# Where the first token block of a hybrid decoder step is normalised: before the transposes instead of after them

## Chip, cores and metric

One core of a Trainium2 chip runs the whole program. The metric is the time of one execution in microseconds (us), the median of several runs.

## What is computed

One decoder layer for 1024 prompt tokens and 8 sample tokens (1032 in all) of width 1024: a half-step SwiGLU, a mixer (a diagonal state-space group beside a gated short convolution), a second half-step SwiGLU, and a last norm. All of it is float32. The part that matters here is the very first one:

```python
def rmsnorm(x, g):
    r = lax.rsqrt(jnp.mean(xf * xf, axis=-1, keepdims=True) + EPS)
    return (xf * r * g)
def swiglu(x, w_gate, w_up, w_down):
    return (jax.nn.silu(x @ w_gate) * (x @ w_up)) @ w_down
h = x + 0.5 * swiglu(rmsnorm(x, ffn1_norm), ffn1_w_gate, ffn1_w_up, ffn1_w_down)
```

## The kernel before

**Layout and precision.** Activations are kept transposed: 8 chunks of 128 channels on the partitions, the 1032 tokens along the free dimension, in 3 blocks of 344 columns. A float32 product is made of three matmuls in a reduced form: high part of the weights by high part of x, high by low, low by high (`product3`, L1142 to L1144, three matmuls of 128x344). A high part is a rounded copy written by ACT; a low part is what DVE gets when it subtracts the high part from the raw value. I call the three matmuls a triple. A block of tokens needs one triple for each of 8 chunks and for each of two weights, gate and up: 16 triples.

**How x comes in.** Nine token tiles (8 of 128 prompt tokens with 1024 channels, one of 8 sample tokens) are loaded by the SP queue. For each tile:
- ACT (`x_rms`, L1864 and L1866) squares and sums the rows and takes the root; for tiles 4 and 7 DVE makes the squares (`x_square`, L2512). DVE makes the reciprocal (`x_root`, L2507).
- PE transposes the tile in 8 pieces into two PSUM banks (`x_transpose`, L1294). The two banks are freed by copies into HT, the transposed x: by DVE for tiles 0, 1, 2, 7 and 8 (L2499), by ACT for tiles 3 to 6 (`x_copy`, L1876). PE can't transpose a tile before the copies of the tile before it have ended.
- PE spreads the tile's 128 reciprocals over all partitions with one small matmul (`x_spread`, L1305); ACT copies that from PSUM into R (L1694).

When R and HT are there for a whole block (tiles 0 to 2 for the first, 0 to 5 for the second), DVE multiplies HT by the norm's gain and R for each chunk (`scaled`, L2341), ACT writes the high part XH (`upper`, L1689), and DVE the low part XL (`lower`, L2347). PE's triple of gate waits for the low part of its chunk.

**What sets the order.** Each engine has one list, written out by hand, and works through it in order; semaphores tie the lists together. For PE the triples of a block stand in a fixed order: in the first block gate chunks 0 to 5 are alone, then gate and up take turns, and the last 5 are up alone. Transposes and spreads are hung behind named triples by a table whose keys are (block, 0 for gate or 1 for up, chunk), in the call of `ffn("1", ...)`. In the lists of ACT and DVE the work for one tile or chunk stands between that for others: `uppers` in ACT's list, and in DVE's a table `{chunk: work}` that is done before the low part of the chunk ahead. Weights are split in the same way: `first_up` and `first_lo` (L1886, L2518) for the first gate weights, `split_hi` and `split_lo` (L1676, L2310) for the first up weights.

**A second place.** In the state-space part, PE computes y for 4 groups of 8 (`("y", j)`): matmuls with a table T0 (L1550), then with a table CB (L1559). For j = 1 the T0 table's load adds 16 to `y_tab[1]`, the CB table's load (L1072) to `y_state[1]`; PE waits for the first ahead of the T0 matmuls, and for the second ahead of the CB matmuls.

Of the kernel before, what the change touches and what calls it, by code (L numbers as in the profile page):

```python
# [12 lines left out]
P = 128  # L13
# [349 lines left out]
def hybrid_trunk(nc, a, o):  # L363
# [11 lines left out]
    with ctx:  # L375
# [114 lines left out]
        st2 = ExitStack()  # L490
        sb("over_XHM", [P, 6, 4, TW], F32, st2)
# [186 lines left out]
        y_state = [sem(f"y_state_{j}") for j in range(2)]  # L678
# [142 lines left out]
        def x_bank(s):  # L821

            if s < 6:
                return AB[1][1 + s % 2], s - 2 if s >= 2 else None
            return AB[1][2], s - 1

# [62 lines left out]
        def _(sp):  # L889
# [249 lines left out]
        def _(pe):  # L1139
# [167 lines left out]

            def x_next(transposes, spreads):
# [11 lines left out]
            def parameters():  # L1320
# [216 lines left out]
            for j in range(WC):  # L1537
                unit = UNITS[("y", j)]
                pe.wait_ge(y_tab[j], 16 if j < 2 else 32)
# [11 lines left out]
                if j < 2:  # L1551
                    pe.wait_ge(y_state[j], 32 if j == 0 else 16)
# [115 lines left out]
        def _(act):  # L1668
# [627 lines left out]
        def _(dve):  # L2296
# [196 lines left out]
            def x_tile(s):  # L2493
                m = P if s < S8 else DEC
                for h in range(2):
                    if h == 1 and s == 2:
                        x_root(s)
# [3 lines left out]
                if s != 2:  # L2501
                    x_root(s)
# [18 lines left out]
            def x_scaled(tb, last_tile, after={}):  # L2521
                if tb == 0:
                    dve.wait_ge(gain_in, 16)
# [5 lines left out]
            x_tile(0)  # L2529
            x_tile(1)  # L2530
            x_tile(2)
# [825 lines left out]
```

## Time and profile before

| | |
|---|---|
| time, median of 3 runs | 1778.51 us (1778.49 to 1779.38) |
| the profiled execution's own time | 1777.77 us |
| its span | 1775.8 us |
| busy share of the span | PE 99%, DVE 74%, ACT 37%, POOL 36% |
| chain of work that ended last | PE 97%, DVE 2% |
| mean granted clock of PE | 0.998 |

The span is what the profiler saw from the first to the last instruction; 1.97 us lie around it. Matmuls overlap, so a row's length is not its price on PE: the price is the distance from its start to that of the next row. PEclk is the clock that the chip granted PE, 1.00 for 2.4 GHz and 0.50 for 1.2 GHz.

### The profile page before, as it was taken

What the parts mean: (1) busy time and instruction counts of PE and PEld (TensorE: products, weight loads), DVE (VectorE), ACT (ScalarE), POOL (GpSimd) and SP (SyncE); (2) the same over time, 40 slices, a digit from 0 to 9 for tenths busy, and PEclk for the clock granted to TensorE, in tenths of its full rate; (3) what the DMA queues carried; (4) which work ended last, traced back from release to release, by engine and by line L of the source; (5) the groups of instructions that cost most, each with busy time, mean ns of one, the idle gap of its engine ahead of it and who ended that gap; (6) DMA issues with size and microseconds to landing.
All of it is one profiled execution on the core that took longest, in us unless ns stands there. A gap on an engine that the chain in (4) does not pass through costs nothing.

```text
span 1775.8 us, 31747 instructions
## 1 busy us (share of the span) xinstructions
PE 1761.2 (99%) x11953; PEld 1749.0 (98%) x11953; DVE 1318.1 (74%) x2434; ACT 650.6 (37%) x1278; POOL 642.7 (36%) x669
## 2 busy tenths in 40 slices
PE   8999999999999999999999999999999999999998
PEld 7999999999999999999999999999999999999998
DVE  7658978778877876813775769977887797788766
ACT  7411333333433333533112545333333333333324
POOL 2787232332333232203995221233233322323321
PEclk9999999999999999999999999999999999999999
DMA  6142111112111111365113501111111111111112
GB/s 174 36 131 94 45 54 49 54 48 61 42 54 54 48 54 51 136 131 124 48 42 115 169 14 54 48 54 48 54 48 54 54 46 57 48 54 48 54 49 96
DMA packets 162663, 119.75 MB, mean 67 GB/s; under 512 B 10274, under 2 KB 156258, under 8 KB 162004
## 3 DMA queue, kind: packets, MB, share of 16 engines
q1 hardware_dynamic: 157028, 110.10, 21.1%
q0 software_dynamic: 864, 5.28, 0.9%
q10 hardware_dynamic: 4624, 2.36, 0.6%
q8 instruction: 99, 1.62, 0.4%
q14 instruction: 48, 0.39, 0.1%
HBM read 102.01 MB, written 15.72 MB: 66 GB/s over the span
## 4 chain that ended last, share of the span: by engine, by line
PE 97%; DVE 2%; ACT 0%; issue 0%; DVEq 0%; POOL 0%; POOLq 0%
PE bank_pair L1142 26%; PE bank_pair L1144 25%; PE bank_pair L1143 25%; PE bank_down L1142 6%; PE bank_down L1144 6%; PE bank_down L1143 6%; DVE HT L2324 1%; DVE XL L2347 1%; PE bank_pair L1559 0%; PE bank_pair L1531 0%; PE bank_pair L1655 0%; PE bank_pair L1550 0%; PE bank_pair L1252 0%; PE bank_down L1294 0%; DVE T L2341 0%; DVE S L2341 0%
## 5 line engine op out<-in xcount | busy, mean ns | idle before, releaser
L1142 PE MATMUL bank_pair<-XHM,U_hi 128*128 128x344 f32 x720 | 230.4, 320 | 0.2 <-DVE XLM L2369 0.2
L1144 PE MATMUL bank_pair<-XHM,U_lo 128*128 128x344 f32 x720 | 229.7, 319 | 0.0
L1143 PE MATMUL bank_pair<-XLM,U_hi 128*128 128x344 f32 x720 | 229.7, 319 | 0.0
L2587 DVE SCALAR_TENSOR_TENSOR HT<-bank_pair,HT 128x344 f32<-128x344 f32 x378 | 186.2, 508 | 50.9 <-PE bank_pair L1144 50.7
L3244 POOL TENSOR_TENSOR U_lo<-AST,U_hi 128x512 fp32r<-128x512 f32 x74 | 106.0, 1434 | 266.2 <-ACT U_hi L1719 266.2
L1142 PE MATMUL bank_pair<-XH,U_hi 128*128 128x344 f32 x608 | 194.1, 319 | 0.0
L1144 PE MATMUL bank_pair<-XH,U_lo 128*128 128x344 f32 x608 | 194.1, 319 | 0.0
L1143 PE MATMUL bank_pair<-XL,U_hi 128*128 128x344 f32 x608 | 194.0, 319 | 0.0
L1142 PE MATMUL bank_pair<-XH,WH 128*128 128x344 f32 x576 | 186.6, 324 | 4.4 <-DVE XL L2347 4.3
L1143 PE MATMUL bank_pair<-XL,WH 128*128 128x344 f32 x576 | 184.2, 320 | 0.0
L1144 PE MATMUL bank_pair<-XH,WL 128*128 128x344 f32 x576 | 184.2, 320 | 0.0
L3226 POOL TENSOR_TENSOR U_raw<-AST 128x512 f32<-128x512 f32 x36 | 47.8, 1328 | 353.0 <-PE bank_pair L1144 314.9
L1719 ACT ACTIVATE U_hi<-U_raw 128x512 fp32r<-128x512 f32 x224 | 139.0, 623 | 94.2 <-DMA U_raw<-in_ffn_w_up 48.5
L2587 DVE SCALAR_TENSOR_TENSOR HT<-bank_down,HT 128x344 f32<-128x344 f32 x270 | 133.8, 507 | 21.4 <-PE bank_down L1144 20.9
L1143 PE MATMUL bank_pair<-XLX,U_hi 128*128 128x344 f32 x448 | 143.4, 320 | 0.0
L1144 PE MATMUL bank_pair<-XHX,U_lo 128*128 128x344 f32 x448 | 143.1, 320 | 0.0
L1142 PE MATMUL bank_pair<-XHX,U_hi 128*128 128x344 f32 x448 | 143.1, 319 | 0.0
L2548 DVE TENSOR_TENSOR U_lo<-U_raw,U_hi 128x512 fp32r<-128x512 f32 x186 | 138.1, 744 | 0.0
L1142 PEld LDWEIGHTS bank_pair<-XHM,U_hi 128*128 128x128 f32 x720 | 135.2, 188 | 0.6 <-DVE XLM L2369 0.5
L1143 PEld LDWEIGHTS bank_pair<-XLM,U_hi 128*128 128x128 f32 x720 | 135.2, 188 | 0.0
L1144 PEld LDWEIGHTS bank_pair<-XHM,U_lo 128*128 128x128 f32 x720 | 135.2, 188 | 0.0
L1953 ACT ACTIVATE HH<-HR 128x344 fp32r<-128x344 f32 x110 | 52.3, 490 | 198.0 <-DVE HR L2638 79.1
(402 smaller groups left out, 4920.9 us busy)
## 6 DMA issues: line engine op xcount, KB each, us to landing
DQ_raw<-in_ffn_w_down SPq DMA_DIRECT2D x52, 256.0 KB, 2.9
U_raw<-in_ffn_w_gate SPq DMA_DIRECT2D x40, 256.0 KB, 3.0
AST<-in_ffn_w_gate SPq DMA_DIRECT2D x40, 256.0 KB, 3.0
U_raw<-in_ffn_w_up SPq DMA_DIRECT2D x40, 256.0 KB, 3.3
AST<-in_ffn_w_up SPq DMA_DIRECT2D x40, 256.0 KB, 2.9
RAW<-in_w_in SPq DMA_DIRECT2D x16, 512.0 KB, 4.1
DQR<-in_ffn_w_down SPq DMA_DIRECT2D x25, 256.0 KB, 2.9
X<-in_x_prompt SPq DMA_DIRECT2D x8, 512.0 KB, 8.4
```

The costliest lines, as they stand in the source:

```text
L1142: pe.matmul(out, wh, xh, start=first, stop=False, skip_group_check=onto)
L1143: pe.matmul(out, wh, xl, start=False, stop=False, skip_group_check=onto)
L1144: return pe.matmul(out, wl, xh, start=False, stop=last, skip_group_check=onto)
L1719: act.activation(UH[slot][:, :], src[:, :], ACT.Copy).then_inc(u_hi, 1)
L1953: act.activation(h_hi_of(p, form), h_raw_of(p, form), ACT.Copy).then_inc(h_high, 1)
L2324: ins = dve.tensor_tensor(ht, tile, ht, ALU.add)
L2347: dve.tensor_tensor(XL[:, c, cols(tb)], ring(i), f(XH[:, c, cols(tb)]), ALU.subtract).then_inc(xn_low, 1)
L2548: dve.tensor_tensor(UL[slot][:, :], raw[:, :], f(UH[slot][:, :]), ALU.subtract).then_inc(unit_ready[slot], 1)
L2587: dve.scalar_tensor_tensor(ht, STEP_BANKS[STEP_BANK[n]][:, 0:TW], 0.5, ht, ALU.mult, ALU.add).then_inc(pair_free, 1)
L3226: ins = pool.tensor_tensor(UR[S1][:, :], AST[0][:, :], AST[1][:, :], ALU.add)
L3244: pool.tensor_tensor(UL[slot][:, :], raw[:, :], UH[slot][:, :].bitcast(F32), ALU.subtract).then_inc(unit_ready[slot], 1)
```

## The change

DVE now multiplies token tiles 0, 1 and 2 by their reciprocals while they are still in rows (token on the partition, so that the reciprocal is one number per partition), into HR and a new tile X2S. PE transposes these scaled tiles chunk by chunk into a PSUM bank: two transposes of 128x128 and one plain matmul with the identity for the 88 columns that belong to the block (`x_chunk`). ACT writes the high part straight from that bank with the gain as its scale, and DVE the low part in one instruction: bank by gain, minus the high part. The raw tiles 0 to 2 are still transposed and copied into HT, and their reciprocals still spread: the later parts need both. Only the first block is changed in this way; the second and third are normalised as before.

The core of the diff:

```diff
+            def x_chunk(c):
+                pe.wait_ge(x_scaled, 3)
+                if c >= 2:
+                    pe.wait_ge(*low_count(0, c - 2))
+                for s, at, n in x_pieces:
+                    out, src = chunk_bank(c)[:, at:at + n], scaled_tile[s][:, c * P:(c + 1) * P]
+                    if n == P:
+                        pe.transpose(out, src, IDENT[:, :])
+                    else:
+                        pe.matmul(out, src, IDENT[:, 0:n], start=True, stop=True).then_inc(xn_tmp, 1)
...
-            x_next((0, 1), (0,))
-            x_next((2,), (1, 2))
-            ffn("1", DOWN1, 0, {(0, 0, 0): lambda: x_next((3,), ()), (0, 0, 2): lambda: x_next((4,), ()),
-                                (0, 0, 3): lambda: x_next((), (3,)), (0, 0, 4): lambda: x_next((5,), ()),
-                                (0, 0, 5): lambda: x_next((), (4,)), (0, 0, 6): lambda: x_next((), (5,)),
+            x_next((0, 1), ())
+            x_chunk(0)
+            x_chunk(1)
+            ffn("1", DOWN1, 0, {(0, 0, 0): lambda: x_behind(2, (), ()), (0, 0, 1): lambda: x_behind(3, (), (0, 1, 2)),
+                                (0, 0, 2): lambda: x_behind(4, (2,), ()), (0, 0, 3): lambda: x_behind(5, (), ()),
+                                (0, 0, 4): lambda: x_behind(6, (3,), ()), (0, 0, 5): lambda: x_behind(7, (), ()),
+                                (0, 0, 6): lambda: x_next((4,), (3,)), (0, 1, 1): lambda: x_next((5,), ()),
+                                (0, 1, 2): lambda: x_next((), (4,)), (0, 1, 4): lambda: x_next((), (5,)),
                                 (0, 1, 3): lambda: x_next((6,), ()), (0, 1, 5): lambda: x_next((7,), ()),
...
-                pe.wait_ge(y_tab[j], 16 if j < 2 else 32)
+                pe.wait_ge(y_tab[j], 16 if j == 0 else 32)
...
             def uppers(first, last):
                 for i in range(first, last):
-                    upper(0, i)
+                    if i < DC:
+                        act.wait_ge(xn_tmp, i + 1)
+                        act.activation(XH[:, i, cols(0)], chunk_bank(i), ACT.Copy, scale=GAIN[:, 0, i:i + 1]).then_inc(xn_hi, 1)
+                    else:
+                        upper(0, i)
...
             x_rms(2)
+            act.wait_ge(gain_in, 16)
+            first_up(0)
+            uppers(0, 2)
+            first_up(1)
+            uppers(2, 4)
             x_spread(0)
             x_spread(1)
             x_spread(2)
-            first_up(0)
-            uppers(0, 2)
-            first_up(1)
+            uppers(4, 5)
             x_rms(3)
-            uppers(2, 3)
+            uppers(5, 6)
             split_hi(1, 0)
+            uppers(6, 7)
             x_copy(3)
-            uppers(3, 5)
+            uppers(7, 8)
             x_rms(4)
+            x_spread(3)
             x_copy(4)
-            uppers(5, 6)
-            x_spread(3)
             x_rms(5)
             x_copy(5)
-            uppers(6, 7)
             x_spread(4)
-            uppers(7, 8)
             x_spread(5)
...
+            def x_scale(s):
+                dve.wait_ge(x_in[s], 16)
+                dve.wait_ge(rcp_x, s + 1)
+                dve.tensor_scalar(scaled_tile[s], X[:, s, :], RS[:, s:s + 1], None, ALU.mult).then_inc(x_scaled, 1)
...
+                    dve.wait_ge(xn_hi, c + 1)
+                    dve.scalar_tensor_tensor(XL[:, c, cols(0)], chunk_bank(c), GAIN[:, 0, c:c + 1], f(XH[:, c, cols(0)]),
+                                             ALU.mult, ALU.subtract).then_inc(xn_low, 1)
...
-            x_scaled(0, 2, {1: lambda: first_lo(0), 3: lambda: (x_root(3), first_lo(1)), 4: lambda: x_square(4), 5: lambda: split_lo(1, 0), 6: lambda: x_root(4),
-                            7: lambda: x_root(5)})
+            first_block({0: lambda: first_lo(0), 1: lambda: x_copies(1), 2: lambda: first_lo(1), 5: lambda: x_copies(2),
+                         6: lambda: x_root(3), 7: lambda: split_lo(1, 0)})
+            x_square(4)
+            x_root(4)
+            x_root(5)
```

The CB load of j = 1 now adds to `y_tab[1]`, so that PE waits for both tables ahead of the T0 matmuls of j = 1. The rest of the diff declares X2S and the semaphore of the scaled tiles, which takes the place of `y_state[1]`.

**PE at its first triples.** A row with XH, XL and WH or WL is one matmul of a triple, one with IDENT and X a transpose of a raw tile, one with IDENT and RS a spread. Before:

```order
L1305 MATMUL bank_pair<-IDENT,RS 128x128 [waits rcp_x]
L1305 MATMUL bank_pair<-IDENT,RS 128x128 [waits rcp_x,spread_free]
L1142 MATMUL bank_pair<-XH,WH 128x344 [waits xn_low,first_low]
L1143 MATMUL bank_pair<-XL,WH 128x344
L1144 MATMUL bank_pair<-XH,WL 128x344
L1294 MATMUL bank_down<-IDENT,X 128x128 [waits xt_free_0,x_in_3]
L1294 MATMUL bank_down<-IDENT,X 128x128 x3
L1294 MATMUL bank_down<-IDENT,X 128x128 [waits xt_free_1]
L1294 MATMUL bank_down<-IDENT,X 128x128 x3
```

Now (IDENT with HR or X2S is a chunk's piece):

```order
L1327 MATMUL bank_pair<-IDENT,HR 128x128 [waits x_scaled]
L1327 MATMUL bank_pair<-IDENT,HR 128x128
L1329 MATMUL bank_pair<-IDENT,X2S 128x88
L1327 MATMUL bank_pair<-IDENT,HR 128x128 [waits x_scaled]
L1327 MATMUL bank_pair<-IDENT,HR 128x128
L1329 MATMUL bank_pair<-IDENT,X2S 128x88
L1154 MATMUL bank_pair<-XH,WH 128x344 [waits xn_low,first_low]
L1155 MATMUL bank_pair<-XL,WH 128x344
L1156 MATMUL bank_pair<-XH,WL 128x344
L1327 MATMUL bank_pair<-IDENT,HR 128x128 [waits xn_low,x_scaled]
L1327 MATMUL bank_pair<-IDENT,HR 128x128
L1329 MATMUL bank_pair<-IDENT,X2S 128x88
```

Ahead of the first triple stand two chunks instead of two spreads, and behind it a chunk instead of a raw tile.

**PE at the spread of tile 5.** Before, it is the spread in this piece, behind the gate triple of chunk 6:

```order
L1142 MATMUL bank_pair<-XH,WH 128x344 [waits w_split_1]
L1143 MATMUL bank_pair<-XL,WH 128x344
L1144 MATMUL bank_pair<-XH,WL 128x344
L1142 MATMUL bank_pair<-XH,WH 128x344 [waits xn_low,w_split_0]
L1143 MATMUL bank_pair<-XL,WH 128x344
L1144 MATMUL bank_pair<-XH,WL 128x344
L1305 MATMUL bank_pair<-IDENT,RS 128x128 [waits rcp_x,spread_free]
L1142 MATMUL bank_pair<-XH,WH 128x344
L1143 MATMUL bank_pair<-XL,WH 128x344
L1144 MATMUL bank_pair<-XH,WL 128x344
```

Now it is the spread in this piece, behind the up triple of chunk 4, and the transposes of tile 7 follow one triple later:

```order
L1154 MATMUL bank_pair<-XH,WH 128x344
L1155 MATMUL bank_pair<-XL,WH 128x344
L1156 MATMUL bank_pair<-XH,WL 128x344
L1317 MATMUL bank_pair<-IDENT,RS 128x128 [waits rcp_x,spread_free]
L1154 MATMUL bank_pair<-XH,WH 128x344
L1155 MATMUL bank_pair<-XL,WH 128x344
L1156 MATMUL bank_pair<-XH,WL 128x344
L1306 MATMUL bank_down<-IDENT,X 128x128 [waits xt_free_0,x_in_7]
L1306 MATMUL bank_down<-IDENT,X 128x128 x3
L1306 MATMUL bank_down<-IDENT,X 128x128 [waits xt_free_1]
L1306 MATMUL bank_down<-IDENT,X 128x128 x3
```

Before, eight of the first block's 16 triples stood behind this spread; now three do.

**DVE from the first reciprocal on.** Before:

```order
L2507 RECIPROCAL RS<-RS 128x1 [waits sqrt_x]
L2499 COPY HT<-bank_down 128x4x128 [waits xt_full]
L2341 SCALAR_TENSOR_TENSOR S<-HT,GAIN,R 128x344 [waits xt_free_0,xt_free_1,spread_free,gain_in]
L2341 SCALAR_TENSOR_TENSOR S<-HT,GAIN,R 128x344
L2518 TENSOR_TENSOR WL<-RAW,WH 128x256 [waits first_high]
L2347 TENSOR_TENSOR XL<-S,XH 128x344 [waits xn_hi]
L2341 SCALAR_TENSOR_TENSOR S<-HT,GAIN,R 128x344
```

Now:

```order
L2543 RECIPROCAL RS<-RS 128x1 [waits sqrt_x]
L2560 TENSOR_SCALAR HR<-X,RS 128x1024 [waits rcp_x,x_in_0]
L2543 RECIPROCAL RS<-RS 128x1 [waits sqrt_x]
L2560 TENSOR_SCALAR HR<-X,RS 128x1024 [waits rcp_x,x_in_1]
L2543 RECIPROCAL RS<-RS 128x1 [waits sqrt_x]
L2560 TENSOR_SCALAR X2S<-X,RS 128x1024 [waits rcp_x,x_in_2]
L2554 TENSOR_TENSOR WL<-RAW,WH 128x256 [waits first_high,gain_in]
L2568 SCALAR_TENSOR_TENSOR XL<-bank_pair,GAIN,XH 128x344 [waits xn_hi]
L2533 COPY HT<-bank_down 128x4x128 [waits xt_full] x2
```

Three scalings of 128x1024 stand ahead of the first low part, and a low part is one instruction that reads PSUM.

## Rows read from the trace of the kernel before

**Rows 1.** Waits of PE over the whole run: us in total, times, longest us.

```profile
PE bank_pair L1142 <- DVE XL L2347: 4.3, 4, 2.4
```

**Rows 2.** The same view from 45 us to the end.

```profile
PE bank_down L1142 <- DVE HT L2324: 0.3, 1, 0.3
PE bank_pair L1142 <- DVE XLM L2369: 0.2, 1, 0.2
```

**Rows 3.** Busy time by stretch: us, PE, PEld, DVE, ACT, POOL, PEclk, DMA share, GB/s.

```profile
10.00:12.00 2.00, 0.01 (x1) 0.00 (x0) 1.59 (x4) 1.73 (x5) 1.32 (x3) 1.00 1.03 319
12.50:15.85 3.35, 3.35 (x14) 3.29 (x15) 3.07 (x8) 3.32 (x8) 0.00 (x0) 0.50 1.04 391
...
23.50:31.50 8.00, 7.98 (x61) 7.63 (x60) 7.00 (x16) 6.38 (x16) 3.23 (x4) 1.00 0.17 10
```

**Rows 4.** Timeline of PE in the first 32 us: start, length, line, tiles.

```profile
6.48 1.16 PE L1294 MATMUL bank_down<-IDENT,X 128*128 128x128 f32 x8 [0.37 <-DVE HT L2499]
7.47 0.39 PE L1305 MATMUL bank_pair<-IDENT,RS 128*128 128x128 f32 x2
...
12.42 0.53 PE L1142 MATMUL bank_pair<-XH,WH 128*128 128x344 f32 x1 [2.41 <-DVE XL L2347]
...
20.20 1.04 PE L1294 MATMUL bank_down<-IDENT,X 128*128 128x128 f32 x8
21.00 0.41 PE L1142 MATMUL bank_pair<-XH,WH 128*128 128x344 f32 x1
...
23.55 0.38 PE L1305 MATMUL bank_pair<-IDENT,RS 128*128 128x128 f32 x2
23.69 0.40 PE L1142 MATMUL bank_pair<-XH,WH 128*128 128x344 f32 x1
...
24.24 0.32 PE L1142 MATMUL bank_pair<-XH,WH 128*128 128x344 f32 x1
...
24.72 0.32 PE L1142 MATMUL bank_pair<-XH,WH 128*128 128x344 f32 x1
...
31.56 0.41 PE L1142 MATMUL bank_pair<-XH,WH 128*128 128x344 f32 x1
```

**Rows 5.** Timeline of DVE in the same stretch.

```profile
5.64 1.29 DVE L2499 COPY HT<-bank_down 128x512 f32<-128x512 f32 x2 [5.64 <-PE bank_down L1294]
...
15.81 1.22 DVE L2512 SCALAR_TENSOR_TENSOR JUNK<-X 128x1024 f32<-128x1024 f32 x1
16.95 0.08 DVE L2512 DVE_READ_ACCUMULATOR JUNK<-X 128x1 f32 x1
...
24.28 0.58 DVE L2341 SCALAR_TENSOR_TENSOR S<-HT,GAIN,R 128x344 f32<-128x344 f32 x1 [0.88 <-ACT R L1694]
...
30.84 0.15 DVE L2507 RECIPROCAL RS<-RS 128x1 f32<-128x1 f32 x1
```

**Rows 6.** Timeline of ACT in the same stretch.

```profile
23.97 0.28 ACT L1694 ACTIVATE R<-bank_pair 128x128 f32<-128x128 f32 x1 [1.12 <-PE bank_pair L1305]
24.14 1.06 ACT L1864 ACTIVATE JUNK<-X 128x1024 f32<-128x1024 f32 x1
...
25.52 0.48 ACT L1689 ACTIVATE XH<-S 128x344 fp32r<-128x344 f32 x1
26.30 1.09 ACT L1876 ACTIVATE HT<-bank_down 128x512 f32<-128x512 f32 x2 [0.30 <-PE bank_down L1294]
```

**Rows 7.** Groups by shape over the whole run: busy us, mean ns, idle before.

```profile
L2326 DVE SCALAR_TENSOR_TENSOR HT<-bank_down,HT 128x344 f32<-128x344 f32 x96 | 48.8, 513 | 44.6 <-PE bank_down L1144 44.4
...
L1808 ACT ACTIVATE S<-bank_pair 128x344 f32<-128x344 f32 x12 | 5.4, 456 | 14.3 <-PE bank_pair L1144 14.1
```

**Rows 8.** Timeline of SP's DMA queue at the y stage.

```profile
965.25 0.37 SPq L1072 DMA_DIRECT2D CB<-ca_scratch  x1
```

**Rows 9.** DMA issues between 965.0 and 965.5 us: KB each, us to landing.

```profile
CB<-ca_scratch SPq DMA_DIRECT2D x1, 512.0 KB, 4.3
```

**Rows 10.** Timeline of PE at the y stage.

```profile
969.06 1.89 PE L1550 MATMUL bank_pair<-U,S 128*128 128x136 f32 x14
```

More of the change, by code:

```diff
@@ L490, in hybrid_trunk @@
         st2 = ExitStack()
+        sb("over_XHL", [P, 2 * DC - 1, NT], F32, st2)
+        X2S = sb("X2S", [P, D], F32, st2)
+        st2.close()
+        st2 = ExitStack()
         sb("over_XHM", [P, 6, 4, TW], F32, st2)
@@ L677, in hybrid_trunk @@
         y_tab = [sem(f"y_tab_{j}") for j in range(WC)]
-        y_state = [sem(f"y_state_{j}") for j in range(2)]
+        y_state = [sem("y_state_0")]
+        x_scaled = sem("x_scaled")
         z_out = [sem(f"z_out_{j}") for j in range(WC)]
@@ L825, in x_bank, with chunk_bank @@
             return AB[1][2], s - 1
+        scaled_tile = [HR[:, 0, 0:D], HR[:, 1, 0:D], X2S[:, :]]
+        x_pieces = ((0, 0, P), (1, P, P), (2, 2 * P, TW - 2 * P))
+        def chunk_bank(c):
+            return AB[0][1 + c % 2][:, 0:TW]
         def low_count(k, i):
@@ L1306, in x_spread, with x_behind @@
                           ).then_inc(spread_full, 1)
+            def x_chunk(c):
[8 more added lines that the diff above has]
+                        pe.matmul(out, src, IDENT[:, 0:n], start=True, stop=True).then_inc(xn_tmp, 1)
+            def x_behind(chunk, transposes, spreads):
+                if chunk is not None:
+                    x_chunk(chunk)
+                x_next(transposes, spreads)
             def x_next(transposes, spreads):
@@ L2491, in _, with x_copies @@
             dve.wait_ge(const_done, 3)
-            def x_tile(s):
+            def x_copies(s):
                 m = P if s < S8 else DEC
                 for h in range(2):
-                    if h == 1 and s == 2:
-                        x_root(s)
                     dve.wait_ge(xt_full, 2 * s + h + 1)
@@ L2500, in x_tile @@
                                     DB[h][:, 0:4 * m].rearrange("p (c n) -> p c n", n=m)).then_inc(xt_free[h], 1)
-                if s != 2:
-                    x_root(s)
+            def x_tile(s):
+                x_copies(s)
+                x_root(s)
             def x_root(s):
@@ L2519, in first_lo, with first_block, normalise_block @@
                                   ).then_inc((first_low, w_split[0])[n], 1)
-            def x_scaled(tb, last_tile, after={}):
-                if tb == 0:
-                    dve.wait_ge(gain_in, 16)
+            def x_scale(s):
+                dve.wait_ge(x_in[s], 16)
+                dve.wait_ge(rcp_x, s + 1)
+                dve.tensor_scalar(scaled_tile[s], X[:, s, :], RS[:, s:s + 1], None, ALU.mult).then_inc(x_scaled, 1)
+            def first_block(after):
+                dve.wait_ge(gain_in, 16)
+                for c in range(DC):
+                    if c in after:
+                        after[c]()
+                    dve.wait_ge(xn_hi, c + 1)
+                    dve.scalar_tensor_tensor(XL[:, c, cols(0)], chunk_bank(c), GAIN[:, 0, c:c + 1], f(XH[:, c, cols(0)]),
+                                             ALU.mult, ALU.subtract).then_inc(xn_low, 1)
+            def normalise_block(tb, last_tile, after={}):
                 dve.wait_ge(spread_free, last_tile + 1)
@@ L2527, in x_scaled @@
                 normalised(0, tb, after)
-            x_tile(0)
-            x_tile(1)
-            x_tile(2)
-            x_scaled(0, 2, {1: lambda: first_lo(0), 3: lambda: (x_root(3), first_lo(1)), 4: lambda: x_square(4), 5: lambda: split_lo(1, 0), 6: lambda: x_root(4),
-                            7: lambda: x_root(5)})
-            x_scaled(1, 5, {9: lambda: x_square(7), 10: lambda: x_root(6), 12: lambda: x_tile(7), 14: lambda: x_tile(8)})
-            x_scaled(2, 8)
+            x_copies(0)
+            x_root(0)
+            x_scale(0)
+            x_root(1)
+            x_scale(1)
+            x_root(2)
+            x_scale(2)
+            first_block({0: lambda: first_lo(0), 1: lambda: x_copies(1), 2: lambda: first_lo(1), 5: lambda: x_copies(2),
[3 more added lines that the diff above has]
+            x_root(5)
+            normalise_block(1, 5, {9: lambda: x_square(7), 10: lambda: x_root(6), 12: lambda: x_tile(7), 14: lambda: x_tile(8)})
+            normalise_block(2, 8)
             lambda_rows()
```

6 lines of the change are left out of this document (3 added, 3 removed).

## Prediction

> **What bounds the kernel now.** I first asked where PE waits, since the chain that ended last is PE's to 97%. Over the whole run its largest wait is for the low parts of x: 4.3 us in four pieces, the longest 2.4 [rows 1]; after 45 us it waits for 0.5 us in all [rows 2]. So whatever moves PE's work in the first 40 us comes out at the end one to one: there is no later wait to take up a delay or to eat a gain. Next the stretches [rows 3]: from 10 to 12 us PE does nothing; from 12.50 to 15.85 the granted clock is 0.50, the lower of its two levels; from 23.50 to 31.50 PE is busy for 7.98 of 8.00 us. The timeline then gives the two marks on which everything hangs: the spread of tile 5 at 23.55, and the gate triple of the second block's chunk 1 at 31.56 [rows 4], 8.0 us later.
>
> **Why these two marks.** The second block's norm starts on DVE when ACT has read the spread of tile 5: spread at 23.55, ACT's copy at 23.97, DVE's first product at 24.28 [rows 4 to 6]. From there DVE has a fixed list: products and low parts, the squares of tile 7, the copies of tile 7, and its root at 30.84 [rows 5]. PE's list behind chunk 0 of that block is held by that root (spread of tile 7), and goes on at 31.56. The change leaves this list as it is, but moves the spread of tile 5 on PE from behind the gate triple of chunk 6 to behind the up triple of chunk 4. Before, PE had 8.0 us of own work to do meanwhile; now it has three triples of the first block, two of the second, two spreads and the transposes of tiles 7 and 8, some 4.3 us. So the 8.0 us can't shrink, and **the change is worth what it does to the time of that one spread**.
>
> **Prices on PE, full clock.** Eight transposes: 0.80 (20.20 to 21.00). A spread: 0.14 (23.55 to 23.69). A triple: 0.48 (24.24 to 24.72), and 0.55 when another kind of work stands ahead of it (23.69 to 24.24) [rows 4]. A chunk is two transposes, 0.20, and a plain matmul with 88 instead of a spread's 128 columns, at most 0.14: I take 0.35. At clock 0.50 all of it doubles.
>
> **Part 1, the start: three scalings ahead of the first triple.** DVE copies tile 0 from 5.64 to 6.93 and then does root, scaling, root, scaling, root, scaling. The trace has no single-source DVE row on SBUF tiles. From above I bound one scaling by the squares of the same 128x1024 tile, 1.14 (15.81 to 16.95); from below by the copy of half as many elements, 1.29 / 2 = 0.65 [rows 5]. I take 1.14, the row of the same size and memory. The Trainium skill ("VectorE: DVE Perf Modes", Mode 2×_2P) says that a float32 tensor_scalar between SBUF tiles uses both read ports and gives two elements a cycle; by that an estimate of one scaling is 0.6 us, three would save about 1.5 us, and the sum below would be 1784.3. No row here shows that mode.
>
> With a root at 0.15 [rows 5] and 0.1 for the hand-off, three rounds are 3 x 1.39 = 4.2: the first chunk starts at 11.1. Behind it: the chunk at half clock 0.70, ACT's high part 0.46 and DVE's low part 0.51 (rows of the same shape that read PSUM [rows 7]), and three hand-offs, 0.3. The first triple starts at 13.1, against 12.42 before [rows 4]: 0.7 later. The copies of tiles 1 and 2 and the two weight splits still lie on DVE, behind it.
>
> **Part 2, from the first triple to the spread of tile 5.** PE now has ahead of that spread 13 triples (6.2), chunks 2 to 7 (2.1), the transposes of tiles 2 to 6 (4.0), the spreads of tiles 0 to 4 (0.7) and about ten restarts of triples behind other work at 0.07 (0.7): 13.7 us at full clock. New in this are the chunks; the transposes of tile 2 and three spreads used to lie ahead of the first triple, where PE had time; tile 6's transposes and five triples used to lie behind the spread. On top:
> - The half clock. I let it last as long as before, 3.35 us [rows 3], from the first chunk at 11.1; 1.35 us of it fall behind the first triple and cost 0.7.
> - The spread of tile 2 shares a bank with that of tile 0 and waits until ACT has read it; ACT must first write the high part of chunk 3. Chunk's result 0.2, 0.46, copy 0.17 (23.97 to 24.14 [rows 6]) and hand-offs 0.2, less two spreads: 0.7.
> - The first up triple waits for the low part of the up weights (1.14 for 128x1024), which DVE now makes only behind low part 6. From the end of chunk 4, ACT has high part 4, tile 3's squares and root (24.14 to 25.52: 1.4 [rows 6]), high part 5, the up weights' high part (0.95: a tile of the squares' size, 1.06 less the overlap of rows) and high part 6, 3.7 with three times 0.46; then 0.5 and 1.14 on DVE and hand-offs 0.4: 5.7. PE has 4.3 of work there (chunks 5 to 7, three triples, tiles 2 and 3). Wait: 1.4.
> - Tile 5's transposes wait for ACT's copy of tile 4, half a tile at 0.5 (1.09 for two [rows 6]), which stands behind its copy of spread 3: 1.2 from that spread's result on, less one triple: 0.7.
>
> So 13.1 + 13.7 + 0.7 + 2.8 = 30.3 for the spread of tile 5, 6.8 later than before.
>
> **Part 3, the tail.** 8.0 later, at 38.3, chunk 1 of the second block: 6.8 later than 31.56. The largest new wait sits here: the transposes of tile 7 come one triple behind the spread, but need ACT's copy of tile 6, which stands behind the copy of R (0.17), tile 6's squares (1.4) and the high part of the second block's chunk 0: in before from 23.97 to 26.30 and half of 1.09 [rows 6], 2.9 us, less 0.5 for the triple, so PE stands for some 2.4.
>
> **Part 4, the rest.** At y for j = 1 PE now waits for the CB load before its T0 matmuls. It is issued at 965.25 and lands 4.3 later, at 969.55 [rows 8, 9]; PE started there at 969.06 [rows 10]. Cost 0.5. The eight products of the first block that DVE no longer makes, and the XH hand-off they cost, are in the sum by their absence. On SP's queue the load of the next up weights waits for the split that now comes some 5 us later, and the loads behind it with it; they are used after the 48 triples of all three blocks (48 x 0.48 = 23 us), and that covers it. POOL's list is not touched.
>
> **Sum.** 6.8 + 0.5 = 7.3. The profiled execution took 1777.77; with it 1785.1. The median, 1778.51, is 0.74 above that execution: **1785.8 us, 0.41% slower**.
>
> **Rivals.**
> - *The half clock lasts longer.* Before, the level fell behind 2.4 us without a matmul [rows 4]. Now PE has nothing from the end of tile 1's transposes to the first chunk, some 3.5 us, and behind it short chunks with waits between. If the stretch is twice as long, another 1.7 us of work is lost: 1787.5. The Trainium skill speaks for this: "TensorE: Matmul & The Clock Gate", Part 4, says that transposes do not count as activity in the way matmuls do, and the first block is now richer in transposes. The trace speaks against that rule: eight transposes of tile 1 took 0.99 us from 6.48 to 7.47 [rows 4], close to the full-clock 0.80, with nothing but transposes before them.
> - *The first block is fed, and the change does no harm.* The place is the stretch between the first chunk and the spread of tile 5; the mechanism, that chunks two ahead and two banks hide ACT and DVE behind PE. If none of the three waits appears (2.8), the clock stays at full (0.7 there, 0.35 in the first chunk) and a scaling costs its lower bound (1.5), the sum is 7.3 - 5.3 = 2.0: 1780.5, within 0.2%. It decides where those waits together stay under 1 us. Against it: the up weights' split stands where it stands in DVE's list. A gain is hardly left: 13.7 us of PE's own work behind a first triple at 11.3 already put the spread past 23.55.
> - *The tail is shorter.* If PE's 4.3 us and not DVE's list set it, 3.7 are saved: 1782.1. Against it: before, DVE idled for little in that stretch, 7.00 of 8.00 busy [rows 3].
>
> **How the numbers follow.** A measurement of this kernel can tell about 0.2%, 3.6 us, from no change. The forecast has 0.64 (its own range, from the scaling's lower bound to a us more of hand-offs, is 1783 to 1787), the longer half clock 0.18, the fed block 0.09, the shorter tail 0.05, and 0.04 is for an error in the rows that would make it a gain. Slower by over 0.2% are the first two and half of the short tail: 0.84. Within: 0.12. Faster: 0.04. The range 1781.0 to 1788.5 leaves out the fed block, the gain and the far end of the slow clock.
>
> **What would show it.** In the changed profile: the spread of tile 5 near 30 us; a wait of 2 to 2.5 us ahead of tile 7's transposes, released by ACT's copy; one of about 1.4 ahead of the first up triple, released by DVE's split; PE without waits after 45 us, as before; scalings of 0.65 to 1.2 us. I am wrong if the spread of tile 5 comes before 27 us, or if it comes at 30 and the second block's chunk 1 less than 7 us behind it.

## The result and the profile after

The changed kernel took 1787.05 us (median of 6 runs, 1785.51 to 1790.39), the kernel before 1778.50 beside it (1777.92 to 1780.13): ratio 1.0048, 95% interval 1.0035 to 1.0061, slower. The forecast was 1785.8, in a range of 1781.0 to 1788.5. The profiled execution has a span of 1785.4 us, against 1775.8: 9.6 more.

PE's waits over the whole run of the changed kernel (us in total, times, longest), to set beside [rows 1, 2]:

```profile
PE bank_pair L1327 <- DVE X2S L2560: 3.4, 1, 3.4
PE bank_down L1306 <- ACT HT L1907: 2.7, 2, 2.2
...
PE bank_pair L1154 <- DVE WL L2346: 1.1, 1, 1.1
PE bank_pair L1154 <- DVE XL L2568: 0.7, 1, 0.7
PE bank_pair L1581 <- DMA CB<-ca_scratch: 0.5, 2, 0.3
```

The waits for DVE's low parts of the first block are down from 4.3 to 0.7. In their place stand the wait for the third scaling, two for ACT's copies of transposed tiles, one for the up weights, and two at y.

Busy time by stretch (columns as in [rows 3]):

```profile
11.00:12.00 1.00, 1.00 (x8) 0.80 (x6) 0.09 (x1) 0.55 (x1) 0.58 (x2) 0.72 1.15 333
12.00:18.00 6.00, 5.29 (x22) 4.93 (x22) 4.27 (x7) 2.66 (x6) 0.54 (x1) 0.50 1.04 362
18.00:19.00 1.00, 1.00 (x9) 0.99 (x9) 0.00 (x0) 0.28 (x1) 0.90 (x1) 0.86 1.01 371
35.00:38.50 3.50, 3.50 (x17) 3.49 (x17) 3.50 (x9) 2.92 (x8) 0.89 (x1) 0.55 0.26 41
```

The half clock, 3.35 us long before [rows 3], now lasts 6.8 us: 0.56 in the first of these rows (0.28 / 0.5), 6.0 in the second, 0.28 in the third. And there is a second one near 36 us that the kernel before did not have.

PE's timeline, the lines that answer to [rows 4]:

```profile
10.77 0.44 PE L1327 MATMUL bank_pair<-IDENT,HR 128*128 128x128 f32 x2 [3.40 <-DVE X2S L2560]
...
12.74 0.63 PE L1154 MATMUL bank_pair<-XH,WH 128*128 128x344 f32 x1 [0.71 <-DVE XL L2568]
...
16.23 1.86 PE L1317 MATMUL bank_pair<-IDENT,RS 128*128 128x128 f32 x6
17.75 0.63 PE L1154 MATMUL bank_pair<-XH,WH 128*128 128x344 f32 x1
...
20.29 0.38 PE L1327 MATMUL bank_pair<-IDENT,HR 128*128 128x128 f32 x2
20.51 0.35 PE L1329 MATMUL bank_pair<-IDENT,X2S 128*128 128x88 f32 x2
20.65 0.41 PE L1154 MATMUL bank_pair<-XH,WH 128*128 128x344 f32 x1
...
23.19 0.35 PE L1329 MATMUL bank_pair<-IDENT,X2S 128*128 128x88 f32 x2
24.67 0.42 PE L1154 MATMUL bank_pair<-XH,WH 128*128 128x344 f32 x1 [1.13 <-DVE WL L2346]
...
27.13 0.32 PE L1156 MATMUL bank_pair<-XH,WL 128*128 128x344 f32 x1
27.92 1.06 PE L1306 MATMUL bank_down<-IDENT,X 128*128 128x128 f32 x8 [0.47 <-ACT HT L1907]
...
31.82 0.38 PE L1317 MATMUL bank_pair<-IDENT,RS 128*128 128x128 f32 x2
...
34.88 1.52 PE L1306 MATMUL bank_down<-IDENT,X 128*128 128x128 f32 x8 [2.22 <-ACT HT L1907]
...
40.41 0.41 PE L1154 MATMUL bank_pair<-XH,WH 128*128 128x344 f32 x1
```

In order: first chunk, first triple, spreads 0 to 2, a chunk at full clock (20.29 to 20.65: 0.36), the first up triple and tile 5's transposes (each with the row ahead of it), the spread of tile 5, tile 7's transposes, the second block's chunk 1. The two marks of the forecast: the spread of tile 5 at 31.82 (before 23.55, +8.27), chunk 1 at 40.41 (before 31.56, +8.85).

DVE in the same stretch, beside [rows 5], and one line of ACT:

```profile
6.84 0.75 DVE L2560 TENSOR_SCALAR HR<-X,RS 128x1024 f32<-128x1024 f32 x1
...
7.77 0.75 DVE L2560 TENSOR_SCALAR HR<-X,RS 128x1024 f32<-128x1024 f32 x1
9.69 0.16 DVE L2543 RECIPROCAL RS<-RS 128x1 f32<-128x1 f32 x1 [1.17 <-ACT RS L1897]
9.96 0.75 DVE L2560 TENSOR_SCALAR X2S<-X,RS 128x1024 f32<-128x1024 f32 x1
10.63 0.46 DVE L2554 TENSOR_TENSOR WL<-RAW,WH 128x256 fp32r<-128x256 f32 x1
...
32.55 0.58 DVE L2377 SCALAR_TENSOR_TENSOR S<-HT,GAIN,R 128x344 f32<-128x344 f32 x1 [2.72 <-ACT R L1725]
...
38.81 0.16 DVE L2543 RECIPROCAL RS<-RS 128x1 f32<-128x1 f32 x1
```

```profile
8.19 1.06 ACT L1895 ACTIVATE JUNK<-X 128x1024 f32<-128x1024 f32 x1 [0.76 <-DMA X<-in_x_prompt]
```

A scaling's row is 0.75 us long, and the next row starts 0.67 behind it (9.96 to 10.63). The third came late because ACT, which squares tile 2 first, waited 0.76 for that tile's load; the three later kernels with the same start show the first chunk at 9.7 to 9.9 in their profiles, so about 0.9 us of this start is a late load that they don't have. The table below therefore also gives the distance from the first triple to the second block's start on DVE, which is free of that.

At y, the first T0 matmuls of the first, second and third group:

```profile
L1581 PE MATMUL bank_pair<-U,SQ x14: 277/279/280, 973.9 to 975.4; 128*128 128x136 f32 x14
L1581 PE MATMUL bank_pair<-U,S x14: 279/279/383, 978.2 to 979.9; 128*128 128x136 f32 x14
L1581 PE MATMUL bank_pair<-U,T x14: 279/279/383, 982.7 to 984.3; 128*128 128x136 f32 x14
```

Before, these start at 965.06, 969.06 and 973.16. So +8.85 at chunk 1 is +8.9 at y: it came through one to one. Within y another 0.7 is added (8.8 from the first to the third, before 8.1): 0.3 up to the second group, where the change moved the wait, and 0.4 up to the third, whose wait the change doesn't touch.

### The profile page after: what moved, and what is told of

Same layout as the page of the kernel before. It is cut to its first block, busy times and chain, and to the rows that moved or that the text cites. A ratio compares the mean times of both kernels' runs of the same rounds, so it can differ in the third digit from the quotient of the medians.

```text
span 1785.4 us, 31815 instructions
## 1 busy us (share of the span) xinstructions
PE 1766.6 (99%) x11985; PEld 1754.0 (98%) x11985; DVE 1319.6 (74%) x2429; ACT 651.4 (36%) x1278; POOL 643.2 (36%) x669
## 4 chain that ended last, share of the span: by engine, by line
PE 96%; DVE 2%; DMA 1%; ACT 1%; issue 0%; SPq 0%; DVEq 0%
PE bank_pair L1154 26%; PE bank_pair L1156 25%; PE bank_pair L1155 25%; PE bank_down L1154 6%; PE bank_down L1156 6%; PE bank_down L1155 5%; DVE HT L2360 1%; DVE XL L2383 0%; PE bank_pair L1562 0%; DMA CB<-ca_scratch 0%; PE bank_pair L1686 0%; DMA X<-in_x_prompt 0%; PE bank_pair L1264 0%; PE bank_down L1306 0%; DVE T L2377 0%
```

## The experiments

Marks of all profiled executions, in us. "DVE": DVE's first product of the second block. "Way": from the first triple to that. "y": first T0 matmul. "In y": from there to the third group's first. "Low clock": time at half clock, from the mean granted clock of 9 to 20 us (0.69 is 11 x 0.31 / 0.5 = 6.8 us, 0.84 is 3.5). The ratio is to the kernel before, run beside each (its median 1778.33 to 1778.67).

| kernel | first triple | DVE | way | low clock, 9 to 20 | y | in y | median | ratio, 95% interval |
|---|---|---|---|---|---|---|---|---|
| before | 12.42 | 24.28 | 11.86 | 3.5 | 965.1 | 8.1 | 1778.50 | |
| the change | 12.74 | 32.55 | 19.81 | 6.8 | 973.9 | 8.8 | 1787.05 | 1.0048 [1.0035, 1.0061] |
| before, spread 5 late | 12.32 | 27.43 | 15.11 | 3.5 | 968.7 | 8.1 | 1782.11 | 1.0022 [1.0013, 1.0030] |
| before, filler | 11.92 | 23.74 | 11.82 | 0 | 964.5 | 9.0 | 1779.13 | 1.0004 [0.9995, 1.0013] |
| change, spread 5 early | 12.07 | 29.96 | 17.89 | 6.8 | 970.4 | 8.9 | 1784.99 | 1.0040 [1.0028, 1.0053] |
| change, filler | 12.53 | 30.95 | 18.42 | 0 | 972.3 | 8.4 | 1786.60 | 1.0047 [1.0034, 1.0059] |
| change, up split early | 11.70 | 30.04 | 18.34 | 3.5 | 971.4 | 10.0 | 1786.87 | 1.0046 [1.0033, 1.0060] |
| change, all three | 12.79 | 28.71 | 15.92 | 0 | 969.3 | 8.5 | 1783.09 | 1.0024 [1.0014, 1.0034] |
| reordered | 12.33 | 24.41 | 12.08 | 0 | 964.8 | 8.6 | 1778.50 | 1.0000 [0.9991, 1.0008] |
| reordered, y wait undone | 12.71 | 24.80 | 12.09 | 0 | 965.4 | 8.1 | 1778.36 | 0.9998 [0.9989, 1.0007] |
| reordered, no filler | 12.18 | 26.49 | 14.31 | 6.8 | 966.8 | 9.8 | 1780.52 | 1.0014 [1.0005, 1.0023] |
| reordered, short filler | 11.75 | 24.42 | 12.67 | 0 | 964.7 | 8.1 | 1778.04 | 0.9995 [0.9986, 1.0004] |

### Only the place of the spread, in the kernel before

```diff
-(0, 0, 5): lambda: x_next((), (4,)), (0, 0, 6): lambda: x_next((), (5,)),
+(0, 0, 5): lambda: x_next((), (4,)), (0, 1, 4): lambda: x_next((), (5,)),
```

> The kernel before, with one edit: PE does the spread of tile 5 behind the up triple of chunk 4, where the change puts it, instead of behind the gate triple of chunk 6. No chunk, no scaling, nothing else of the change. Theory (the place of this spread on PE sets the second block): five triples and the transposes of tile 6 now lie ahead of it, 5 x 0.48 + 0.8 = 3.2 us, so the spread comes at about 26.7 instead of 23.55, the second block's chunk 1 at 34.2 to 34.8 instead of 31.56, and the kernel takes 2.6 to 3.2 us more (1781.1 to 1781.7, ratio 1.0015 to 1.0018). Rival (what costs is only the chunks' extra work on PE and its slow clock, the place of the spread is covered by PE's other work): chunk 1 within 0.5 of 31.56 and no change of the time.

Measured: DVE's second block 3.15 later, y 3.7 later, the time 3.8 more in the median (before in these runs 1778.33), 0.4 above the theory's range. From this kernel's waits and its PE timeline (spread of tile 5, tile 7's transposes, chunk 1):

```profile
PE bank_down L1294 <- ACT HT L1876: 2.2, 1, 2.2
```

```profile
26.70 0.38 PE L1305 MATMUL bank_pair<-IDENT,RS 128*128 128x128 f32 x2
...
29.77 1.56 PE L1294 MATMUL bank_down<-IDENT,X 128*128 128x128 f32 x8 [2.22 <-ACT HT L1876]
...
35.28 0.40 PE L1142 MATMUL bank_pair<-XH,WH 128*128 128x344 f32 x1
```

The rival falls. One small matmul moved down PE's list costs 3.8 us, with none of the chunks and scalings; and it brings the change's tail exactly: the same wait of 2.22 and 35.28 - 26.70 = 8.58 to chunk 1, where the change has 40.41 - 31.82 = 8.59. The theory had at most 8.1 there (34.8 - 26.7); the rest goes with the second stretch of half clock, which comes here too.

### The clock, in both kernels

```diff
             x_next((2,), (1, 2))
+            keep_clock(AB[0][0], 22)
```

```diff
             x_next((0, 1), ())
+            keep_clock(AB[0][0], 28)
             x_chunk(0)
```

The first is for the kernel before, the second for the changed one. The transposes write a bank that the first triple then starts anew.

> The kernel before, with 22 idle transposes of the identity on PE between the spread of tile 2 and the first triple, where PE has nothing to do for 2.4 us, so that the granted clock should not fall. Theory (the first block of the kernel before waits for DVE, so the half clock costs it nothing): the granted clock from 12.5 to 15.9 is 1.0, the waits for DVE's low parts grow by what the triples gain, the spread of tile 5 stays within 0.3 of 23.55 and the time within 0.5 us of before. Rival (the half clock is paid in full): 1.7 us less, ratio 0.9990, and the spread of tile 5 near 21.9.

> The changed kernel, with 28 idle transposes of the identity on PE between the transposes of tile 1 and the first chunk, where PE stood for 3.4 us before the clock fell. Theory (the slow clock is caused by that gap, and in the first block of the changed kernel it is paid): the granted clock from 11 to 18 is near 1.0, the spread of tile 5 comes 1.5 to 2.0 us sooner (29.8 to 30.3 instead of 31.82), chunk 1 of the second block at 38.0 to 38.9, ratio to before 1.0035 to 1.0040. First rival (transposes do not keep the clock up, as Part 4 of the Trainium skill's page TensorE: Matmul & The Clock Gate has it): the clock falls as in the change, spread of tile 5 within 0.3 of 31.8, ratio 1.0048. Second rival (the first block now hangs on ACT's and DVE's lists, so a faster PE only waits more): clock near 1.0 and the spread of tile 5 still within 0.4 of 31.8.

Measured, 9 to 20 us, first the kernel before without and with the filler, then the changed one without and with it:

```profile
9.00:20.00 11.00, 7.10 (x38) 6.33 (x37) 10.30 (x23) 9.86 (x23) 2.25 (x4) 0.84 1.04 350
```

```profile
9.00:20.00 11.00, 8.32 (x61) 7.47 (x62) 10.34 (x22) 10.01 (x23) 2.83 (x4) 1.00 1.04 347
```

```profile
9.00:20.00 11.00, 8.52 (x45) 7.95 (x46) 5.83 (x11) 5.49 (x14) 2.57 (x4) 0.69 1.05 360
```

```profile
9.00:20.00 11.00, 9.19 (x74) 8.65 (x73) 7.21 (x13) 6.26 (x15) 2.47 (x4) 1.00 1.04 346
```

With the filler the granted clock stays at 1.00 in both. In the kernel before that is worth nothing: the way to the second block is 11.82 against 11.86, DVE being busy 10.34 of 11 us (10.30 without). In the changed kernel the way is 1.4 shorter and y starts 1.7 earlier, as the theory had it for these marks, so both rivals fall as they stand. But a part of the 3.4 us that 6.8 at half clock stand for only turns into waits, which was the second rival's mechanism: PE waits 1.5 for low parts where it had waited 0.7, of it 0.9 against 0.7 ahead of the first triple. At the end of the span 0.8 is left: behind y PE waits 1.0 in this execution and 0.2 in that of the change. In the timed runs the gain can't be told from none: ratio 1.0047, where the theory had 1.0035 to 1.0040 and the rivals 1.0048. What the low clock costs here is shown by the marks of one execution alone.

The Trainium skill ("TensorE: Matmul & The Clock Gate", Part 4) says that transposes do not count as activity in the way matmuls do; the two rows with the filler differ from it, since nothing but transposes filled the gaps and the granted clock stayed at 1.00; the measurement decides.

### The spread of tile 5 early, the up weights' split early, and both with the filler

```diff
-(0, 1, 2): lambda: x_next((), (4,)), (0, 1, 4): lambda: x_next((), (5,)),
+(0, 1, 2): lambda: x_next((), (4, 5)),
```

```diff
             first_up(1)
+            split_hi(1, 0)
             uppers(2, 4)
...
             uppers(5, 6)
-            split_hi(1, 0)
...
-first_block({0: lambda: first_lo(0), 1: lambda: x_copies(1), 2: lambda: first_lo(1), 5: lambda: x_copies(2),
-             6: lambda: x_root(3), 7: lambda: split_lo(1, 0)})
+first_block({0: lambda: first_lo(0), 1: lambda: x_copies(1), 2: lambda: first_lo(1), 3: lambda: split_lo(1, 0),
+             5: lambda: x_copies(2), 6: lambda: x_root(3)})
```

> The changed kernel, with the spread of tile 5 on PE moved up from behind the up triple of chunk 4 to behind that of chunk 2, right behind the spread of tile 4. Theory (this spread sets the second block): two triples and the transposes of tile 6 go from ahead of it to behind it, 1.8 us; the spread comes at 30.0 instead of 31.82, the second block's chunk 1 at 37.8 to 38.6 instead of 40.41 (the lower end if the second stretch of half clock goes too), the time is 1.8 to 2.6 us less than the changed kernel's, ratio to before 1.0033 to 1.0038. Rival (PE's own work in the first block is all that counts, in whatever order): chunk 1 within 0.4 of 40.4, ratio 1.0048 as for the change.

> The changed kernel, with the split of the up weights made earlier: its high part on ACT right behind the second half of the gate weights' (instead of behind high part 5), its low part on DVE ahead of low part 3 (instead of 7). Theory (the first up triple is late because of this split, and its delay goes on to the spread of tile 5): the wait of 1.13 ahead of the first up triple is gone, the spread of tile 5 comes 0.9 to 1.1 us sooner than 31.82, chunk 1 of the second block at 39.3 to 39.5 (up to 0.6 sooner still if the second stretch of half clock goes), ratio to before 1.0040 to 1.0043. Rival (another wait takes its place: tile 5's transposes for ACT's copy of tile 4, which is as late as before): that wait grows from 0.47 to 1.4, the spread of tile 5 stays within 0.3 of 31.8, ratio 1.0048.

> The changed kernel with three edits together: the spread of tile 5 right behind that of tile 4, the up weights' split early, 28 idle transposes ahead of the first chunk. Theory (the three effects lie in one chain ahead of the spread of tile 5 and add up: 1.8 + 1.0 + 1.6 us): spread of tile 5 at 27.0 to 27.6, the tail back at 8.0 without a second stretch of half clock, chunk 1 of the second block at 35.0 to 35.6, which is still 3.4 to 4.0 later than before, ratio to before 1.0021 to 1.0028. Rival (they cover one another, so the largest alone counts): spread of tile 5 not before 29, ratio 1.0035 or more.

Measured: with the spread early the way is 1.9 shorter (1.8 expected), and 28 to 40 us runs at clock 1.00, with a wait of 0.6 and not 2.2 ahead of tile 7's transposes. The ratio, 1.0040, is a little above the expected 1.0033 to 1.0038, and its interval doesn't part it from the change's.

```profile
28.00:40.00 12.00, 10.89 (x77) 10.03 (x77) 10.02 (x26) 9.69 (x27) 4.08 (x5) 1.00 0.30 53
```

The early split is mixed. From that kernel's waits:

```profile
PE bank_down L1306 <- ACT HT L1907: 3.1, 2, 2.2
...
PE bank_pair L1581 <- DMA CB<-ca_scratch: 1.8, 1, 1.8
```

The wait for the split is gone, but the one ahead of tile 5's transposes has grown from 0.47 to 0.9 (3.1 less 2.2), by half of what the rival said; so 0.7 us is left. The way is 1.5 shorter; the other 0.8 fits the low clock, which in this execution lasted 3.5 and not 6.8 us; that share is not shown apart. At y PE then waited 1.8 for the coefficients, and of the 2.5 us that y came sooner 1.2 went within y. The ratio, 1.0046, decides nothing between the theory (1.0040 to 1.0043) and the rival (1.0048).

All three edits: the way is 3.9 shorter, near to 1.9 + 1.4 + 0.7 = 4.0, so they do lie in one chain and add up; chunk 1 comes at 35.70 (at most 35.6 expected) and the ratio is 1.0024, as expected. That is still 4.1 us behind the kernel before.

### The lists reordered

Only the order differs from the changed kernel, and the filler. PE's table, cut at "..." and with the new line broken into six:

```diff
-ffn("1", DOWN1, 0, {(0, 0, 0): lambda: x_behind(2, (), ()), (0, 0, 1): lambda: x_behind(3, (), (0, 1, 2)),
...
+ffn("1", DOWN1, 0, {(0, 0, 0): lambda: x_behind(2, (), (0, 1)), (0, 0, 1): lambda: x_behind(3, (2,), (2,)),
+    (0, 0, 2): lambda: x_behind(4, (), ()), (0, 0, 3): lambda: x_behind(5, (3,), ()),
+    (0, 0, 4): lambda: x_behind(6, (4,), ()), (0, 0, 5): lambda: x_behind(7, (5,), (3,)),
+    (0, 0, 6): lambda: x_behind(None, (), (4, 5)), (0, 1, 2): lambda: x_behind(None, (6,), ()),
+    (1, 0, 1): lambda: x_behind(None, (7,), (6,)), (1, 1, 2): lambda: x_behind(None, (8,), (7,)),
+    (1, 1, 3): lambda: x_behind(None, (), (8,)), (1, 1, 4): lambda_rows}, parameters)
```

ACT's list is, from the first high part on: high parts 0 and 1, the second half of the gate weights, the up weights, R of tile 0, high parts 2 and 3, squares of tile 3, high part 4, R of 1 and 2, high part 5, copy of 3, root of 4, high part 6, copy of 4, squares of 5, R of 3, high part 7, copy of 5, R of 4 and 5. DVE makes the squares of tile 4 ahead of low part 5 and the up weights' split ahead of low part 7. In the second block, too, some of ACT's and DVE's work changes places.

> The changed kernel, nothing of its arithmetic changed, with the lists of PE, ACT and DVE in the first 40 us reordered so that the spread of tile 5 comes as early as its inputs let it: PE does it right behind the gate triple of chunk 6, as the kernel before did; the transposes of tiles 2 to 5 and ACT's squares and copies of tiles 3 to 5 move up, the up weights' split too, and 28 idle transposes stand ahead of the first chunk. Theory (the order cost the time, not the extra chunks on PE): spread of tile 5 at 22.5 to 24, DVE's second block from 23.5 to 25 (before 24.28, after the change 32.55), the first matmul of y at 964 to 966 (before 965.1, after the change 973.9), the time 1778 to 1780, ratio 0.9998 to 1.0008. Rival (the chunks' 2.9 us on PE and the scalings ahead of the first triple can't be hidden by any order): first matmul of y at 968 or later, ratio 1.0016 or more.

Measured: every mark lies where the theory put it, and the time is 1778.50, ratio 1.0000. The start of DVE's second block, and PE's and the other engines' stretch from 9 to 20:

```profile
24.41 0.58 DVE L2375 SCALAR_TENSOR_TENSOR S<-HT,GAIN,R 128x344 f32<-128x344 f32 x1 [0.74 <-ACT R L1719]
```

```profile
9.00:20.00 11.00, 10.07 (x87) 9.85 (x86) 8.83 (x16) 8.81 (x20) 2.33 (x4) 1.00 1.04 349
```

All that the change lost came back by the order and by keeping the clock up; the next run parts the two. The rival (the chunks' work can't be hidden) falls: it fits into PE's waits of before, for PE is busy 10.07 of these 11 us, where it was 7.10 in the kernel before.

> The reordered kernel without its 28 idle transposes ahead of the first chunk; nothing else differs. In the reordered kernel PE has no waits from its first triple (12.33) on, so a slow clock can't hide there. Theory (the gap ahead of the first chunk brings the half clock, about twice as long as in the kernel before, and PE pays half of what lies behind the first triple): a stretch of 0.50 that lasts 5 to 7 us from the first chunk on, spread of tile 5 1.5 to 2.5 us later than with the filler (23.2), first matmul of y at 966.3 to 967.3 instead of 964.8, time 1.5 to 2.5 us more, ratio 1.0007 to 1.0014. Rival (the clock returns as soon as in the kernel before, after 3.35 us, because PE is dense behind the first triple): spread of tile 5 within 1.0 us of 23.2, first matmul of y at 965.8 or sooner, ratio below 1.0006.

Measured without the filler: the low clock lasts 6.8 us again, DVE's second block is 2.1 later, y 1.9 later, the median 2.0 more, ratio 1.0014, all as the theory had it; the rival falls. So of the 8.5 us that the change lost, all but 2.0 came back by the order alone. The stretch:

```profile
9.00:20.00 11.00, 9.52 (x54) 9.16 (x55) 7.26 (x14) 6.95 (x15) 2.48 (x4) 0.69 1.04 349
```

So the price of the low clock depends on what stands behind it: nothing for 3.5 us where DVE bounds the first block; for 6.8 us, 1.4 to 1.7 by the marks where ACT and DVE are nearly as late as PE, and 2 where PE has no waits.

> The reordered kernel of the run above, and besides y's wait undone: for j = 1 PE waits for the state coefficients behind its T0 matmuls, as before, not ahead of them. Theory: PE's 0.3 to 0.5 us of waiting for that load at y is gone, the matmuls of the second part of y begin 4.0 behind those of the first (4.3 with the change), and the time is 0.3 to 0.5 us less than with the run above, too little for the timed runs. Rival (the load is later still and the matmuls behind wait the same): the waits for it add up to the same 0.5 as with the change.

```diff
-CAD[:, 8 * j:8 * j + 8, C16:]).then_inc(y_tab[j], 16)
+CAD[:, 8 * j:8 * j + 8, C16:]).then_inc(x_scaled if j == 1 else y_tab[j], 16)
-pe.wait_ge(y_tab[j], 16 if j == 0 else 32)
+pe.wait_ge(y_tab[j], 16 if j < 2 else 32)
...
+                if j == 1:
+                    pe.wait_ge(x_scaled, 19)
```

Measured: no wait for the coefficients at y, 8.1 within y instead of 8.6, so 0.5 us is what the merged wait takes here; the rival falls. In the timed runs it can't be told apart (1778.36 against 1778.50).

> The reordered kernel with 20 idle transposes instead of 28, and with y's wait undone. With 28 they ended at 10.42, 0.7 us behind the third scaling (9.67), and so held the first chunk. Theory (PE's work from the first chunk on is all that counts now): first chunk at 9.6 to 9.9, first triple at 11.7 to 12.0 instead of 12.33, first matmul of y at 964.2 to 964.5 instead of 964.8, no wait for the coefficients at y; together 0.7 to 1.1 us less than with 28, ratio 0.9990 to 0.9996, which the timed runs can hardly tell from before. Rival (the first triple hangs on the gate weights' load and DVE's split of them, not on the first chunk): first triple within 0.2 of 12.33, first matmul of y at 964.7 or later, ratio 0.9998.

Measured: half right. The first triple comes at 11.75, 0.6 sooner, but DVE's second block at 24.42 as with the long filler; the gain went into a wait of the third gate triple that PE did not have with the long filler (it starts 0.75 behind the spread ahead of it, 14.94, where it was 0.14):

```profile
11.75 0.39 PE L1154 MATMUL bank_pair<-XH,WH 128*128 128x344 f32 x1 [0.93 <-DVE XL L2568]
...
15.69 0.40 PE L1154 MATMUL bank_pair<-XH,WH 128*128 128x344 f32 x1 [0.36 <-DVE XL L2568]
```

The time, 1778.04, ratio 0.9995, is within what can be told from no change. No version here beats the kernel before.

## Why the prediction was right, and where it was off

**The argument held.** The change is worth what it does to the spread of tile 5: shown by moving that spread alone (+3.8 us, the interval well above 1), by moving it back (the way 1.9 shorter) and by a reordered kernel in which it comes at its old time, with the filler, and the loss is gone. And a delay at chunk 1 reaches y: from the one to the other it is 933.5 us before (31.56 to 965.1), 933.5 with the change (40.41 to 973.9), 933.4 with the spread moved alone (35.28 to 968.7). The time itself, 1787.05, is nearer to the 1787.5 of the rival with the longer half clock, which had 0.18, than to the forecast's 1785.8, which had 0.64.

**The start.** The scalings were taken at 1.14 each. From start to start they take 0.67, with a step of 0.93 for root and scaling (6.84 to 7.77) where 1.39 was summed: the lower bound, half a copy's 1.29, was right. The estimate of 0.6 from the Trainium skill ("VectorE: DVE Perf Modes", Mode 2×_2P) was nearer than the row of the same size, and the trace, with 0.67, agrees with that rule. The first triple came at 12.74 (forecast 13.1), with a late load of 0.9 in it; without one, in the kernels with the same start, at 11.7 to 12.2. So an over-sized term and a late load met, and that 12.74 is near 13.1 is luck.

**Part 2, to the spread.** Forecast 17.2 us from the first triple (30.3 - 13.1), measured 19.1. By terms:
- PE's own work, 13.7: what is left of 19.1 without the two next terms is 14.1.
- The half clock, 0.7 behind the first triple: **this is the term that failed.** It was let last 3.35 us as before; it lasted 6.8, of which 5.5 behind the first triple (12.74 to about 18.3). For 0.7 of these PE waits at the spread of tile 2, and half of the other 4.8 is 2.4. It is the rival "the half clock lasts longer" that came in here, with the length that the rival named. The price that PE really pays for it is less than 2.4, since the filler shortened the way by 1.4 only.
- The waits, 2.8: 2.6, told by the distances of starts, since a row overlaps the one ahead of it. They are 0.7 at the spread of tile 2 (16.23 to 17.75 is 1.5, three spreads at half clock are 3 x 0.28), 1.3 at the first up triple (23.19 to 24.67 is 1.48, and 20.51 to 20.65 without a wait is 0.14; forecast 1.4) and 0.6 at tile 5's transposes (27.13 to 27.92 is 0.79, less a matmul's 0.16; forecast 0.7). The profile's idle times, 1.13 and 0.47, are that much shorter.

**Part 3, the tail.** The wait ahead of tile 7's transposes was forecast at 2.4, released by ACT's copy, and is 2.22. But the 8.0 us were fixed by DVE's list only as long as the clock stays up. Behind that wait it falls, and PE's work there becomes longer. Before, the transposes of tile 7 started here:

```profile
27.48 1.03 PE L1294 MATMUL bank_down<-IDENT,X 128*128 128x128 f32 x8
```

From there to chunk 1 it was 4.1 us (27.48 to 31.56), and now it is 5.5 (34.88 to 40.41). DVE's root of tile 7 is no longer the last: chunk 1 comes 1.6 behind its start (38.81 to 40.41), before 0.7, and 8.6 behind the spread. All four profiles with the wait of 2.2 have this (the change, its filler and split kernels, and the moved spread in the kernel before), and the others, with 0.6 or less there, have not.

**Part 4, y.** Forecast 0.5, measured 0.7, but only 0.3 of it where it was forecast, at the second group (973.94 to 978.24 is 4.3, before 4.0). The other 0.4 came at the third group by the load that PE waits for there in both kernels. Apart from these waits PE waits 0.7 behind 45 us, before 0.5 [rows 2]: no later wait took anything up, as forecast.

**The sum.** Forecast +7.3: +6.8 at chunk 1 and +0.5. Measured in the profiled execution +8.85 and +0.7, and 9.6 at the end. By terms the start is 0.4 under the forecast, PE's own work 0.4 over, the half clock 1.7 over, the waits 0.2 under, the tail 0.6 over and y 0.2 over, 2.3 together, which is 9.6 less 7.3. The medians differ by 8.55, 1.0 less than the profiled executions: that of the kernel before lay 0.73 below its median (1777.77 against 1778.50), that of the change 0.25 above (1787.30 against 1787.05). The time fell inside the range, 1.25 us above the likeliest case's: what came was the forecast's chain with the rival's longer clock in it, and an over-sized start that took some of it back.

**What stays open.** Why the low clock lasts 3.5 us in some executions and 6.8 in others. The time that PE had nothing to do ahead of it doesn't tell: 2.2 us with the split early (3.5), 2.1 with the spread early and 2.1 in the reordered kernel without filler (6.8). One thing goes with the length in all six profiles without a filler. Where it was 3.5, the clock fell just behind the start of the first triple: at 12.5 before, 13.1 with the spread late, 12.0 with the split early. Where it was 6.8, it fell while PE made the first chunks: at 11.4 in the change, 10.0 with the spread early, 10.1 reordered. There PE stood once more, for 0.6 to 0.7 us ahead of the first triple, with the clock already low. That this is the cause no run shows.

## What to carry to other kernels

Where an engine works through a list in order, ask first which small instruction starts the next stage, and keep it in its place when work is put ahead of it: here the place of a spread of 0.14 us decided 3.8 us. A change that takes work off a bound engine and puts it on another is worth only what the lists around it let through, so move their inputs along with it before judging it. And a new wait on PE can cost a second time, by the clock that falls behind it (here 0.6 us).

## What was not expected of the hardware

- A float32 scaling of 128x1024 from SBUF to SBUF by a column of scalars takes DVE 0.67 us from its start to the next row's (9.96 to 10.63), where squares of the same tile take 1.14 [rows 5].
- The low clock came in stretches of about 3.4 us or twice that; 28 transposes of 128x128, 3.1 us long, in place of an idle gap kept the granted clock at 1.00 throughout 9 to 20 us.
- The load of the coefficients for the second group of y is issued 0.2 us behind y's first matmul in every profile (965.25 and 965.06 before), and yet it costs PE between 0.2 us (the change) and 1.8 (the split early) where PE waits for it ahead of its T0 matmuls; even the kernel before, with the filler, waited 0.8 for the coefficients at a later group. A gain of a us ahead of y can be lost in it.
